# Down-projections of a decoder trunk in seven products of quarter blocks instead of eight

## What was changed

Each down-projection of a wide lane is cut in two along all three axes: the 2816 inner rows by even and odd blocks of 128 (11 each), a pair of output blocks into its two, and the 512 tokens into two halves of 256. The eight products of quarters are replaced by seven (Strassen's scheme in Winograd's form), each of 11 matmuls with 256 columns. For that, VectorE makes sums of activation quarters (`ssum`, bf16), GpSimd makes four sums of weight quarters for each pair of output blocks and pass (`tsum`, entries `dt` of the ring, 11 tiles each, in the same queue as the transfers it issues), and a bank is added to X after each product (`sadd`), because four of the products are needed in more than one quarter of the output: the next product then goes on accumulating in the same bank once the add has read it. Channels A, B and C are the three banks of a pair. The narrow lane keeps its plain matmuls. The weights are streamed in quarters of 11 tiles in place of pieces of 8, 7 and 7. To make room for the sums, the ring goes from 208 to 179 tiles, RS shares ACC's memory, U is halved, and the pool state is moved in two halves; waits are added where memory is now shared. LEADS has new values. The diff, cut to its core:

```diff
-RING = 208
+RING = 179
...
-CUTS = ((0, 8), (8, 15), (15, 22))
+NS = 11
+LATE = 6
+HALVES = ((0, NS), (NS, 2 * NS))
+QUARTERS = (0, 1, 3, 2)
+PRODUCTS = (
+    ("p1", "A", ("dn", 0), 0, 0),
+    ("p2", "C", ("dn", 2), 0, 0),
+    ("p6", "A", ("dt", 1), 1, 0),
+    ("p5", "B", ("dt", 0), 1, 1),
+    ("p7", "A", ("dt", 2), 1, 1),
+    ("p3", "B", ("dn", 3), 1, 0),
+    ("p4", "A", ("dt", 3), 0, 1),
+)
+ENDS = ("p2", "p3", "p4")
+SUMMANDS = ((("dn", 1), ("dn", 0)), (("dn", 3), ("dt", 0)), (("dn", 3), ("dn", 1)), (("dn", 2), ("dt", 1)))
...
-        plan += [("dn", i, (mo, q), hi - lo) for mo in range(KC) for q, (lo, hi) in enumerate(CUTS)]
+        for p in range(KC // 2):
+            plan += [("dn", i, (p, q), NS) for q in QUARTERS]
+            plan += [("dt", i, (p, q), NS) for q in range(4)]
...
+            mo = 2 * x + 1 - q % 2
+            a = _kp(inp["f_w_down"][i], np.arange(mo * 128, mo * 128 + 128))[:, q // 2::2]
         else:
-            lo, hi = CUTS[q]
-            a = _kp(inp["f_w_down"][i], np.arange(x * 128, x * 128 + 128))[:, lo:hi]
...
-            src = self.outs(pi, i, t, "dn", inner, mm, MC)
+            src = self.downs(pi, i, t, inner) if t < 2 else self.outs(pi, i, t, "dn", inner, mm, MC)
...
+    def sums(self, pi, i, t, inner):
+
+        def add(name, units, count, after, rank):
+            us = 0.07 * count + units * 256 * BF16_US
+            return self.dve("ssum", (pi, i, t, name), us, us + 0.09, after=after, rank=rank, signals=("ssum",), t=t, pi=pi, i=i,
+                            name=name)
+        s = {}
+        early, late = inner[:2 * LATE], inner[2 * LATE:]
+        s["1a"] = add("1a", LATE, 1, early, 4)
+        s["3a"] = add("3a", LATE, 1, [s["1a"]], 4)
+        s["2a"] = add("2a", LATE, 1, [s["1a"]], 4)
+        s["1b"] = add("1b", NS - LATE, 1, late + [s["1a"]], 2)
+        s["2b"] = add("2b", NS - LATE, 2, [s["1b"]], 2)
+        s["3b"] = add("3b", NS - LATE, 1, [s["1b"], s["2b"]], 2)
+        s["4"] = add("4", NS, 3, [s["2a"], s["2b"], s["3b"]], 2)
+        return s
+
+    def tsums(self, pi, i, p):
+
+        def at(what):
+            kind, q = what
+            return self.at(pi, kind, i, (p, q))
+        before = None
+        for q, (plus, minus) in enumerate(SUMMANDS):
+            us = 0.1 + NS * 128 * 0.0022
+            before = self.add("tsum", (pi, i, p, q), "pool", us, lag=us + 0.15, behind=[before], rank=5, t=None, load=[at(plus), at(minus)],
+                              signals=("tsum",), makes=at(("dt", q)), plus=at(plus), minus=at(minus))
+
+    def downs(self, pi, i, t, inner):
+
+        s = self.sums(pi, i, t, inner)
+        need = {"p1": inner, "p2": inner, "p6": [s["2a"], s["2b"]], "p5": [s["1a"], s["1b"]],
+                "p7": [s["3a"], s["3b"]], "p3": [s["4"]], "p4": inner}
+        res = [None] * KC
+        added = None
+        for p in range(KC // 2):
+            if t == 0:
+                self.tsums(pi, i, p)
+            bank, read = {}, {}
+            for name, ch, (kind, q), right, low in PRODUCTS:
+                load = self.at(pi, kind, i, (p, q))
+                g = self.pe("prod", (pi, i, t, p, name), NS * 0.1095, t, after=(need[name] if p == 0 else []) + [read.get(ch)],
+                            takes=None if ch in bank else "ps", signals=("grp",), load=[load], i=i, pi=pi, p=p, name=name,
+                            tsum=self.by["tsum", pi, i, p, q] if kind == "dt" else None, read=read.get(ch))
+                first = bank.setdefault(ch, g)
+                g.info["first"] = first
+                added = self.dve("sadd", (pi, i, t, p, name), 0.333, 0.42, after=[g], behind=[added], rank=2,
+                                 gives=(first,) if name in ENDS else (), signals=("res",), t=t, pi=pi, i=i, mo=2 * p + 1 - right,
+                                 low=low, first=first, grp=g)
+                read[ch] = added
+                if name in ("p3", "p4"):
+                    res[2 * p + 1 - right] = added
+        return res
...
-                self.load_after[nextload] = max((used_up[b] for b in olds), key=lambda p: p.order, default=None)
+                for b in olds:
+                    for eng, q in ended_by[b].items():
+                        last = self.load_after[nextload].get(eng)
+                        if last is None or last.order < q.order:
+                            self.load_after[nextload][eng] = q
+                if self.loads[nextload % npass][0] == "dt":
+                    roomy[nextload] = True
+                    nextload += 1
+                    continue
...
-        RS = sb("RS", (128, T0))
+        RS = ACC
...
-        U = sb("U", (128, 2048))
+        U = sb("U", (128, 1024))
+        E = [sb(f"E{t}", (128, NS + LATE, 256), BF16) for t in range(2)]
...
+        def s4_units(t):
+            t0 = LANES[t][0]
+            return [(0, 6, H[:, 0:3, t0:t0 + 512].rearrange("p c (h t) -> p c h t", h=2)),
+                    (6, 10, H[:, 3:5, t0:t0 + 512].rearrange("p c (h t) -> p c h t", h=2)),
+                    (10, 11, H[:, 5:6, t0:t0 + 256].rearrange("p c (h t) -> p c h t", h=1))]
+
+        def s2_units(t):
+            t0 = LANES[t][0]
+            return [(0, 6, E[t][:, NS:NS + LATE, :].rearrange("p (c h) t -> p c h t", h=2)),
+                    (6, 10, H[:, 6:8, t0:t0 + 512].rearrange("p c (h t) -> p c h t", h=2)),
+                    (10, 11, H[:, 5:6, t0 + 256:t0 + 512].rearrange("p c (h t) -> p c h t", h=1))]
+
+        def s1_units(t):
+            return [(lo, hi, E[t][:, lo:hi, :].rearrange("p (c h) t -> p c h t", h=min(2, hi - lo)))
+                    for lo, hi in ((0, 6), (6, 10), (10, 11))]
+
+        def quarter(t, odd, low, lo, hi):
+            return QUART[t][:, lo:hi, odd, low, :].rearrange("p (c h) t -> p c h t", h=min(2, hi - lo))
+
+        def unit(units, k):
+            for lo, hi, v in units:
+                if lo <= k < hi:
+                    n = min(2, hi - lo)
+                    return v[:, (k - lo) // n, (k - lo) % n, :]
+
+        def factor(t, name, k):
+            if name == "p1":
+                return QUART[t][:, k, 0, 0, :]
+            if name == "p2":
+                return QUART[t][:, k, 1, 0, :]
+            if name == "p3":
+                return unit(s4_units(t), k)
+            if name == "p4":
+                return QUART[t][:, k, 1, 1, :]
+            if name == "p5":
+                return E[t][:, k, :]
+            if name == "p6":
+                return unit(s2_units(t), k)
+            return QUART[t][:, k, 0, 1, :]
...
-                        w.wait_ge("mul", O.count("mul", kind, d["pi"], d["i"], conv, k, t))
+                        row = k if conv != "up" else 2 * (k - d["lo"]) + d["q"]
+                        w.wait_ge("mul", O.count("mul", kind, d["pi"], d["i"], conv, row, t))
                         ins = e.matmul(bank_of(d["first"], n), lhsT=wv[:, k - d["lo"], :],
-                                       rhs=inner(d["pi"], d["i"], conv, t, k), start=k == 0, stop=k == d["nk"] - 1)
+                                       rhs=inner(d["pi"], d["i"], conv, t, row), start=k == 0, stop=k == d["nk"] - 1)
...
+                elif p.kind == "prod":
+                    name, ends = d["name"], d["name"] in ENDS
+                    if d["tsum"] is not None:
+                        w.wait_ge("tsum", of(d["tsum"], "tsum"))
+                        wv = ring(p.load[0])
+                    else:
+                        wv = tiles(p.load[0])
+                    wv = wv.rearrange("p (k n) -> p k n", k=NS)
+                    if name in ("p1", "p2", "p4"):
+                        w.wait_ge("mul", O.count("mul", "umul", d["pi"], d["i"], "up", MC - 1, t))
+                    for part in {"p5": ("1a", "1b"), "p6": ("2a", "2b"), "p7": ("3a", "3b"), "p3": ("4",)}.get(name, ()):
+                        w.wait_ge("ssum", O.count("ssum", "ssum", d["pi"], d["i"], t, part))
+                    if d["read"] is not None:
+                        w.wait_ge("res", of(d["read"], "res"))
+                    for k in range(NS):
+                        ins = e.matmul(bank_of(d["first"], 256), lhsT=wv[:, k, :], rhs=factor(t, name, k),
+                                       start=k == 0 and d["first"] is p, stop=k == NS - 1, skip_group_check=True)
                     ins.then_inc(S["grp"], 1)
...
+                elif p.kind == "sadd":
+                    lo = low_tokens(t, 256, d["low"])
+                    x = X[:, d["mo"], lo:lo + 256]
+                    w.wait_ge("grp", of(d["grp"], "grp"))
+                    if p.key[-1] in ("p2", "p3", "p7"):
+                        before = {"p2": "p1", "p3": "p6", "p7": "p5"}[p.key[-1]]
+                        w.wait_ge("res", O.count("res", "sadd", *p.key[:-1], before))
+                    e.tensor_tensor(out=x, in0=bank_of(d["first"], 256), in1=x, op=ALU.add).then_inc(S["res"], 1)
+                elif p.kind == "ssum":
+                    name = d["name"]
```

(102 more changed lines are left out.)

107 lines of the change are left out of this document (70 added, 37 removed), and 8 rows, old and new, of the table LEADS.

## The computation

```python
def conv_ffn(h, prev, w_up, w_conv, b_conv, w_down):
    g, a = jnp.split(h @ w_up, 2, axis=-1)
    gc, new_prev = causal_dwconv3(g, prev, w_conv)
    return (jax.nn.silu(gc + b_conv) * a) @ w_down, new_prev
...
    for i in range(DEPTH):
        kind, j = i % N_MIXERS, i // N_MIXERS
        h = rmsnorm(x, g_mix[i])
        if kind == 0:
            y, st = short_conv_mixer(h, conv_prev[j], a_w_in[j], a_conv[j], a_w_out[j])
...
        elif kind == 1:
            y, v = chunk_mlp_mixer(h, b_w_in[j], b_g_v[j], b_w_s[j], b_bias[j], b_w_out[j])
...
        else:
            y, st = pool_mixer(h, pool_prev[j], start_pos, c_w_group[j], c_scale[j])
...
        x = x + y
        h = rmsnorm(x, g_ffn[i])
        y, st = conv_ffn(h, ffn_prev[i], f_w_up[i], f_conv[i], f_conv_b[i], f_w_down[i])
        new_ffn.append(st)
        x = x + y
```

## Where the time went without the edit

| what | value |
|---|---|
| time, median of 3 runs | 2677.61 us (2676.57 to 2677.76) |
| the profiled execution's own time | 2678.2 us |
| its span, slowest core (core 6) | 2676.6 us (cores 2671.2 to 2676.6 us) |
| TensorE (PE) matmul busy | 2660.5 us, 99%, 15049 matmuls |
| VectorE (DVE) busy | 1644.6 us, 61%, 2778 instructions |
| ScalarE (ACT) busy | 1277.8 us, 48% |
| GpSimd (POOL) busy | 389.3 us, 15%, 750 instructions |
| mean granted TensorE clock | 0.999 to 1.000 on every core |
| chain that ended last | PE 96%, DMA 3% |
| moved by its DMA queues | 214.09 MB, mean 80 GB/s |

### One profiled run, no edit

One profiled execution on the slowest core, in us unless ns is written; L12 is line 12 of the kernel. 1 busy time (PEld: TensorE's weight loads), 2 busy tenths in 40 slices (PEclk: granted clock), 3 DMA queues, 4 the chain that ended last, 5 costly groups with the idle time before them and its releaser, 6 DMA issues.

```text
span 2676.6 us, 46862 instructions; the slowest of 8 cores (2671.2 to 2676.6 us)
## 1 busy us (share of the span) xinstructions
PE 2660.5 (99%) x15049; PEld 1317.5 (49%) x15049; DVE 1644.6 (61%) x2778; ACT 1277.8 (48%) x3195; POOL 389.3 (15%) x750
## 2 busy tenths in 40 slices
PE   9999999999999999999999999999999999999999
PEld 5444444444544444444455555545555555555555
DVE  5676357754864456645777644776568754567654
ACT  3365224653664224643347632466446752237642
POOL 3211111111111111111011111102110111111110
PEclk9999999999999999999999999999999999999999
DMA  9754446555373454557555454527443445453442
GB/s 170 112 81 64 71 72 95 74 77 80 53 103 56 70 87 70 83 73 121 135 78 80 66 81 68 102 36 115 63 71 48 63 70 85 68 83 52 67 73 83
DMA packets 118797, 214.09 MB, mean 80 GB/s; under 512 B 13216, under 2 KB 32032, under 8 KB 118560
## 3 DMA queue, kind: packets, MB, share of 16 engines
q0 software_dynamic: 104256, 185.64, 47.1%
q1 hardware_dynamic: 14304, 25.46, 3.0%
HBM read 384.36 MB, written 12.29 MB: 148 GB/s over the span
## 4 chain that ended last, share of the span: by engine, by line
PE 96%; DMA 3%; POOL 0%; issue 0%; DVE 0%; ACT 0%; SPq 0%; DVEq 0%; ACTq 0%; POOLq 0%
PE PS L957 62%; PE PS L968 30%; DMA WR<-wstream 3%; PE PS L990 2%; PE PS L1046 1%; PE PS L1033 1%; POOL WR L1446 0%; DMA X<-xT 0%; PE PS L983 0%; PE PS L999 0%; PE PS L1019 0%; DVE X L1259 0%; PE PS L1052 0%; SPq L1518 0%; PE PS L1058 0%
## 5 line engine op out<-in xcount | busy, mean ns | idle before, releaser
L957 PE MATMUL PS<-H,WR 128*128 128x512 bf16 (+1 forms) x9256 | 1751.6, 347 | 4.7 <-DMA WR<-wstream 4.5
L957 PEld LDWEIGHTS PS<-H,WR 128*128 128x128 bf16 x9256 | 826.9, 98 | 871.9 <-issue 9.7
L968 PE MATMUL PS<-IN,WR 128*128 128x512 bf16 (+1 forms) x4448 | 865.7, 347 | 2.0 <-issue 1.1
L1446 POOL DMA_DIRECT2D WR<-wstream x724 | 382.3, 533 | 2210.3 <-PE PS L957 1455.7
L968 PEld LDWEIGHTS PS<-IN,WR 128*128 128x128 bf16 x4448 | 397.6, 98 | 413.7 <-issue 2.5
L1374 DVE SCALAR_TENSOR_TENSOR T<-G,PV,T 128x512 f32<-128x512 f32 (+1 forms) x520 | 346.7, 669 | 350.2 <-ACT T L1128 298.3
L1091 ACT ACTIVATE SQ<-X 128x512 f32<-128x512 f32 (+2 forms) x291 | 163.9, 568 | 478.5 <-DVE X L1347 441.3
L1125 ACT COPY G<-PS 128x512 f32<-128x512 f32 (+1 forms) x440 | 230.2, 523 | 285.2 <-PE PS L957 281.2
L1378 DVE SCALAR_TENSOR_TENSOR T<-G,PV,T 128x512 f32<-128x512 f32 (+1 forms) x520 | 345.1, 669 | 27.9 <-DVE T L1374 0.9
L1133 ACT ACTIVATE T<-T 128x512 f32<-128x512 f32 (+1 forms) x440 | 246.4, 566 | 211.7 <-DVE T L1378 204.0
L1394 DVE TENSOR_TENSOR IN<-PS,T 128x512 bf16<-128x512 f32 (+1 forms) x440 | 264.3, 607 | 127.0 <-ACT T L1133 81.1
(11 more groups left out here) (103 smaller groups left out, 771.9 us busy)
## 6 DMA issues: line engine op xcount, KB each, us to landing
WR<-wstream POOLq DMA_DIRECT2D x596, 256.0 KB, 4.4
WR<-wstream POOLq DMA_DIRECT2D x128, 224.0 KB, 3.6
yT<-X SPq DMA_DIRECT2D x32, 256.0 KB, 5.8
X<-xT SPq DMA_DIRECT2D x16, 256.0 KB, 8.4
IN<-xT SPq DMA_DIRECT2D x16, 256.0 KB, 7.1
STFS<-st_f SPq DMA_DIRECT2D x4, 352.0 KB, 4.6
o_fs<-STFS SPq DMA_DIRECT2D x4, 352.0 KB, 2.5
U<-st_p SPq DMA_DIRECT2D x1, 960.0 KB, 12.0
```

The source lines that it names most:

```text
L957: ins = e.matmul(bank_of(p, n), lhsT=wv[:, k, :], rhs=H[:, k, t0:t0 + n], start=k == 0, stop=k == KC - 1)
L968: ins = e.matmul(bank_of(d["first"], n), lhsT=wv[:, k - d["lo"], :], rhs=inner(d["pi"], d["i"], conv, t, k), start=k == 0, stop=k == d["nk ...
L1446: e.dma_start(out=WR[:, lo:lo + a].rearrange("p (a b) -> p a b", a=2), in_=wstream[src:src + 128 * a].rearrange("(p a b) -> p a b", p=128, ...
```

## Forecast, written ahead of the run

TensorE was taken to bound the kernel: 65 us less matmul time gives 2613 us, and 12 us of waits for adds and the smaller ring make 2625 us, 80% range 2606 to 2658.

## On the chip

Change in run time: +7.7%.

The changed kernel is slower: 2886.59 us, median of nine runs (2881.75 to 3299.65), against 2678.05 us for the kernel before; ratio 1.0771, 95% interval 1.0757 to 1.0784. In four of the nine the cores of one die ran at a lower clock than the others, which happens to the kernel before as well; all ratios here leave such runs out, and without them the changed kernel's median is 2883.05 us. The profiled execution took 2881.75 us, its span on the slowest core (core 7) is 2880.0 us.

A forecast was written before the change was run, and what follows sets the result against it.

The forecast's parts named there:

- A 256-column matmul with its own weights costs 0.110 us: Wide down-projections on TensorE: 308 such matmuls, 33.8 us, replace 37.9 us; 4.0 us less per lane and layer, 65 in all.
- A weight sum on GpSimd takes 3.1 us: GpSimd: each of 128 sums of 1408 elements estimated at 3.1 us, from 1.11 us for a pass over 1024 elements.
- VectorE gets some 210 us more and goes to about 71%: VectorE: bank adds and bf16 sums add some 13 us per lane and layer, 210 us in all; share from 61%.
- I give these waits 12 us: TensorE: products waiting for the add before them in VectorE's order, and the smaller ring's short look-ahead, cost 12 us.
- GpSimd's 15 us against 19 for a pair of blocks: Per pair of output blocks, GpSimd's sums and four transfers take 15 us, against some 19 us of TensorE.
- The sample lane, the up-projections and the clock get nothing: Rest of the kernel: the sample lane, the up-projections and TensorE's clock were given no cost.
- The strongest way to slower: GpSimd: 6 us sums make a pair 26 us against 19, transfers queue; about 2725 us; slower in all 0.11.

## Afterwards

### Why the prediction was wrong

Forecast were 2625 us (2606 to 2658) and a chance of 0.86 for faster; measured were 2886.59 us and a ratio of 1.0771.

**The main cause: GpSimd's weight sums hold up VectorE.** While GpSimd subtracts one piece of weights from another in SBUF, a VectorE instruction with both operands in SBUF as a rule doesn't finish; the adds of finished products to X, on which the next product waits, stand behind it, and TensorE idles. With each of the 128 sums cut from 1408 to 16 columns and nothing else changed, the kernel took 2680.0 us (ratio to the kernel before 1.0015) instead of 2886.59 (1.0771): some 200 us by the ratios and by the spans of the profiled runs (2679.6 against 2880.0). VectorE's busy time fell by 234 us, the adds of squares into ACC (512 columns) from 1145 to 684 ns on average, TensorE's idle time from 213 to 63 us, and its busy time by 50 us, as the clock on the slowest core rose from 0.961 to 0.986. With each sum replaced by two fills, 2.7 us together, which write the same tile and read nothing, it took 2682.72 us. So it is not the time that GpSimd spends.

The Trainium skill states this: "SBUF — State Buffer", section "Who interferes with whom", says that a VectorE instruction with two SBUF inputs contends with a GpSimd instruction that reads SBUF, and not with one that only writes it. By that rule the trace agrees: adds into ACC took up to 14.3 us with the sums and at most 0.695 us with the fills, and the adds of products, which read one operand from PSUM, took at most 0.43 us with either.

Point by point:

- *A 256-column matmul with its own weights costs 0.110 us, so seven products save 65 us of TensorE time.* The price was right: eleven take 1.20 us, 0.109 each. The time was not gained: with the sums cut short, the products were worth 34 us against the same kernel with plain down-projections (2680.0 against 2713.78).
- *A weight sum on GpSimd takes 3.1 us.* Right, 2.98.
- *VectorE gets some 210 us more and goes to about 71%.* Its own added work was right in size (1831.4 - 1644.6, 187 us, with the sums cut short); the changed kernel spends 2065.7 us, 72%, but 234 of these are time in which it is held.
- *"I give these waits 12 us"*, for each product's wait for the add before it behind VectorE's queue, and for the smaller ring. This is the step that failed. It set each engine's work against that engine's own free time, VectorE's at 71% and GpSimd's 15 us against 19 for a pair of blocks, and took the two as independent. They are not: the hold-up of VectorE by GpSimd's reads alone cost some 185 us. The 19 us were also too much for the first pass, where the narrow lane has no part: two lanes of 77 matmuls at 0.110 us are 17.
- *The sample lane, the up-projections and the clock get nothing.* Wrong for the clock, which turned idle time into slow time: of the 200 us, 150 are idle time and 50 are matmuls at half rate. The rest of the change was sized too low as well: ring of 179, the new LEADS, the shared memory and its waits, with the down-projections left plain, made 2713.78 us out of 2675.93. That is 38 us, where the sum had 12 for the smaller ring and the waits for the adds together and nothing for the rest.
- *The strongest way to slower was a sum of 6 us on GpSimd with transfers late behind it, 2725 us.* The wrong mechanism: TensorE never waited for a sum in the changed kernel. It isn't empty, though. With three fills in place of each sum, 4.06 us of GpSimd's time, and VectorE free, the kernel took 2732.06 us and TensorE waited 36.1 us for it. At the sum's 2.98 us there was little room left.

The account, in us: 2677 before; -65 for the matmuls; +38 for the rest of the change; +30 that remain up to the 2680 measured with the sums cut short, time that the products lose in idle and slow stretches, in good part at the turn of the passes and behind the pooling layer; +200 for the sums, some 185 of it the hold-up of VectorE and the remainder, some 14, estimated from the runs with two and with three fills. That ends at 2880, the span of the profiled run.

### What to carry to other kernels

Before giving elementwise work to an idle GpSimd, list what VectorE runs at that time and where its operands lie: with two of them in SBUF it mostly stood still here as long as GpSimd read SBUF, and whatever its queue holds behind it comes late, even work that would not have been hindered. The free share of two engines may be counted only when one has been seen to run beside the other. And a scheme that puts a short round trip (product, add, next product in the same bank) on the critical engine pays for each such delay almost in full, 0.86 us for each microsecond that VectorE was held here against 0.29 us where 64 such sums on scratch memory were added to the kernel before, with its long accumulations (29 us for 101 us held; that the short round trips make the difference is argued, not isolated). After idling 5.37 us TensorE was granted 0.58 of its clock for the next 6 us.

### What the hardware did that was not expected

A held instruction of VectorE can outlast more than one GpSimd instruction. An add of squares into ACC that began together with the first of two sums lasted 6.19 us, past the end of the second; the longest lasted 14.3 us, over a row of sums. With a pause of small fills behind every sum the longest was 3.9 us, of an add that had begun 0.5 us ahead of the one sum that it met: having begun first did not save it. The two-operand steps on G and T of the gated part's convolution (L1597, L1601) never took more than 3.4 us in the changed kernel: these did get in between two sums. What decides which of them gets in was not tested.

GpSimd was held too, but by less. Of its 128 sums 91 took 2.83 to 2.89 us and 37 took 3.00 to 3.57 us, and at the start of each of the 37 VectorE had an instruction with two SBUF operands under way or began one. One of them lasted 3.57 us with a sum of activations on VectorE inside it that kept its 0.82 us. And a fill of 1408 bf16 columns on GpSimd took 1.27 us, less than half of the subtraction.
